# Moving all final norms into the first tile of the last expert of a mixture-of-experts kernel

## The edit

All nine norms, and one of the first tile's own rows, run in the first tile of the last expert. Each further tile of that expert gathers its own rows from `sum_rows`, adds its `yrow`, norms them and stores them by two indirect transfers, one into each output. `x_rows{i}` and `x1_back{i}` become one semaphore, `tile_loaded{i}`. Own rows get buffers of their own in MIX.

```diff
-        EARLY = 5
-        NORMS = list(range(EARLY)) + [NT, NT - 1] + list(range(EARLY, NT - 1))
-        LAST_AT = EARLY
+        OWN_AT = 5
+        NORMS = list(range(OWN_AT)) + [NT] + list(range(OWN_AT, NT))
...
         def norm_row(k):
-            return (xg if NORMS[k] == NT else x1c[NORMS[k]])[0:norm_rows(k)]
+            return (own_rows[0] if NORMS[k] == NT else x1c[NORMS[k]])[0:norm_rows(k)]
         def normed(k):
-            b = 2 if k % 2 == 0 else 0
-            return PS[0:norm_rows(k), b:b + 2, :].rearrange("p b n -> p (b n)")
+            return PS[0:norm_rows(k), 2:4, :].rearrange("p b n -> p (b n)")
...
-        def expert_tiles(eng, tile):
+        def expert_tiles(eng, tile, last_expert):
...
                 one(e, True)
-            one(NE - 1, None)
+
+            first, last = first_last(eng, NE - 1)
+            last_expert(first, None)
+            with eng.If(first < last):
+                with eng.Fori(0, last - first) as j:
+                    last_expert(nc.s_assert_within(first + 1 + j, 1, MAXT - 1, skip_runtime_bounds_check_because=
+                                                   "first + 1 + j is at most the expert's last tile"), j)
...
             sp.wait_ge(S("sums_ready"), 1)
-            for i in NORMS:
-                if i == NT:
-                    sp.wait_ge(S("last_summed"), 16)
-                    continue
+            for i in range(NT):
                 M = rows_of(i)
-                sp.dma_start(x1c[i][0:M], acc_dram[i * P:i * P + M, :]).then_inc(S(f"x1_back{i}"), 16)
+                sp.dma_start(x1c[i][0:M], acc_dram[i * P:i * P + M, :]).then_inc(S(f"tile_loaded{i}"), 16)
             for k, i in enumerate(NORMS):
...
                     sp.dma_start(ys if i == NT - 1 else yp[i * P:(i + 1) * P, :], x1c[i][0:rows_of(i)]
-                                 ).then_inc(S("early_stored" if i < EARLY else "stored"), 16)
-            sp.wait_ge(S("early_stored"), 16 * EARLY)
-            sp.wait_ge(S("stored"), 16 * (NT - EARLY))
-            sp.wait_ge(S("last_stored"), 16)
+                                 ).then_inc(S("early_stored"), 16)
+            sp.wait_ge(S("early_stored"), 16 * NT)
...
-            def finish_last(t):
-                pool.wait_ge(S("y_stored"), 16 * t + 16)
-                pool.tensor_copy(scat, table[:, ds(t, 1)]).then_inc(S("scatter_index"), 1)
-                pool.wait_ge(S("scatter_index"), t + 1)
-                pool.tensor_tensor(carrier[:, 2:3], epsc, epsc, ALU.add).then_inc(S("sums_ready"), 1)
-                pool.wait_ge(S("rows_in"), 16 * t + 32)
-                pool.wait_ge(S("gates_in"), t + 2)
+            def gather_own(t, h, j=None):
+                pool.tensor_copy(own_at[h].bitcast(U32), table[:, ds(t, 1)]).then_inc(S("own_index"), 1)
+                pool.wait_ge(S("own_index"), 1 if h == 0 else 2 * j + 3)
+                pool.tensor_tensor(own_at_sample[h].bitcast(I32), own_at[h].bitcast(I32), before_sample, ALU.add
+                                   ).then_inc(S("own_index"), 1)
+
+            def own_sums(h):
+                pool.indirect_dma_start(own_rows[h], None, acc_dram,
+                                        bass.IndirectOffsetOnAxis(ap=own_at[h].bitcast(U32), axis=0),
+                                        bounds_check=TOK - 1, oob_is_err=False).then_inc(S("own_rows_in"), 16)
+
+            def store_own(h):
+                for out, at, n in ((yp, own_at[h], SEQ), (ys, own_at_sample[h], NS)):
+                    pool.indirect_dma_start(out, bass.IndirectOffsetOnAxis(ap=at.bitcast(U32), axis=0), own_rows[h], None,
+                                            bounds_check=n - 1, oob_is_err=False).then_inc(S("own_stored"), 16)
+
+            def next_rows(t):
+                pool.wait_ge(S("xe_turned"), t + 2)
+                gather(t + 2)
+                pool.wait_ge(S("rows_in"), 16 * t + 48)
+                pool.wait_ge(S("gate_rows_in"), 16 * t + 48)
+                keep_gates(t + 2)
+                index(t + 3)
+
+            def last_expert(t, j):
+                if j is None:
+                    gather_own(t, 0)
+                    pool.wait_ge(S("y_stored"), 16 * t + 16)
+                    pool.tensor_tensor(carrier[:, 2:3], epsc, epsc, ALU.add).then_inc(S("sums_ready"), 1)
+                    pool.wait_ge(S("sums_ready"), 1)
+                    pool.wait_ge(S("own_index"), 2)
+                    wait_lo(pool, NE - 1, 4)
+                    own_sums(0)
+                    next_rows(t)
+                    pool.wait_ge(S("ln2_rows"), 32)
+                    for k in range(NT + 1):
+                        add_shift(k)
+                    pool.wait_ge(S("out_ready"), NT + 1)
+                    pool.wait_ge(S("early_stored"), 16 * NT)
+                    store_own(0)
+                    pool.wait_ge(S("own_stored"), 32)
+                    return
+                gather_own(t, 1, j)
+                pool.wait_ge(S("own_index"), 2 * j + 4)
+                pool.tensor_tensor(carrier[:, 2:3], epsc, epsc, ALU.add)
+                own_sums(1)
+                next_rows(t)
+                pool.wait_ge(S("own_ready"), j + 1)
                 pool.tensor_tensor(carrier[:, 3:4], epsc, epsc, ALU.add)
-                pool.indirect_dma_start(xg, None, acc_dram, bass.IndirectOffsetOnAxis(ap=scat, axis=0),
-                                        bounds_check=TOK - 1, oob_is_err=False
-                                        ).then_inc(S("last_rows"), 16)
-                pool.wait_ge(S("ln2_rows"), 32)
-                add_shift(0)
-                for i in range(EARLY):
-                    pool.wait_ge(S(f"x1_back{i}"), 16)
-                pool.wait_ge(S("last_rows"), 16)
-                pool.wait_ge(S("y_copied"), t + 2)
-                pool.tensor_tensor(carrier[:, 4:5], epsc, epsc, ALU.add)
-                pool.indirect_dma_start(acc_dram, bass.IndirectOffsetOnAxis(ap=scat, axis=0), yrow, None,
-                                        compute_op=ALU.add).then_inc(S("last_summed"), 16)
+                store_own(1)
+                pool.wait_ge(S("own_stored"), 32 * j + 64)
             def tile(t, e, last):
-                if last is None:
-                    finish_last(t)
-                    return
                 pool.wait_ge(S("xe_turned"), t + 2)
...
                 index(t + 3)
-            pool.wait_ge(S("counts_ready"), 2)
-            _first, last = first_last(pool, NE - 1)
-            expert_tiles(pool, tile)
-
-
-            for k in range(1, NT + 1 - 2):
-                add_shift(k)
-            pool.wait_ge(S("out_ready"), LAST_AT + 1)
-            pool.wait_ge(S("early_stored"), 16 * EARLY)
-            pool.indirect_dma_start(yp, bass.IndirectOffsetOnAxis(ap=scat, axis=0), xg, None,
-                                    bounds_check=EARLY * P - 1, oob_is_err=False).then_inc(S("last_stored"), 16)
+            expert_tiles(pool, tile, last_expert)
...
-            def y_copy(t, e):
+            def y_copy(t, e, j=None):
                 act.wait_ge(S("unit_used"), 6 * t + 6)
-                act.wait_ge(S("y_stored"), 16 * t + 16)
+                if j is None:
+                    act.wait_ge(S("y_stored"), 16 * t + 16)
+                else:
+                    act.wait_ge(S("own_added"), j + 1)
                 act.wait_ge(S("gates_in"), t + 1)
...
             def norms_last(t, e):
-                act.wait_ge(S("hidden"), 2 * t + 2)
                 act.activation(warm, epso, ACT.Sqrt).then_inc(S("tail_warm"), 1)
...
                     act.wait_ge(S("norm2"), 2 * (k + 1))
-                    if k >= 2:
-                        act.wait_ge(S("out_scaled"), k - 1)
+                    if k >= 1:
+                        act.wait_ge(S("out_scaled"), k)
                     act.activation(normed(k), r, ACT.Identity, bias=nmr[q][0:M], scale=rstd[q][0:M]
...
                 act.activation(hid[:, 256:512], bank(1)[:, 0:256], ACT.Silu).then_inc(S("silu_done"), 1)
-                if last is not None:
-                    xe_hi(t + 1)
+                xe_hi(t + 1)
                 act.wait_ge(S("hid_turned"), 2 * t + 2)
...
                 if last is None:
-                    norms_last(t, e)
                     return
...
                         hi_unit(e + 1, u)
+
+            def last_expert(t, j):
+                tile(t, NE - 1, None)
+                if j is None:
+                    norms_last(t, NE - 1)
+                    return
+                y_copy(t, NE - 1, j)
+                act.wait_ge(S("own_stats"), j + 1)
+                act.activation(sd[2], mv[2][:, 1:2], ACT.Sqrt, bias=epso).then_inc(S("own_dev"), 1)
+                act.wait_ge(S("own_scales"), 2 * j + 2)
+                act.activation(own_rows[1], own_rows[1], ACT.Identity, bias=nmr[2], scale=rstd[2]
+                               ).then_inc(S("own_normed"), 1)
             act.wait_ge(S("tail_eps"), 1)
-            expert_tiles(act, tile)
```

(71 more changed lines are left out.)

## What the kernel has to compute

```python
def hier_moe(x, w_rg, b_rg, w_re, b_re, w_gate, w_up, w_down):
    ...
    expert_id = g_idx[:, None] * EXPERTS_PER_GROUP + top_i
    gate = jnp.sum(jax.nn.one_hot(expert_id, N_EXPERTS, dtype=jnp.float32) * top_w[..., None], axis=1).astype(x.dtype)
    y = jnp.zeros_like(xt)
    for e in range(N_EXPERTS):
        h = jax.nn.silu(xt @ w_gate[e]) * (xt @ w_up[e])
        y = y + gate[:, e:e + 1] * (h @ w_down[e])
    return y.reshape(Bsz, T, D)

x = layer_norm(DEEPNORM_ALPHA * x + m, ln1_g[l], ln1_b[l])
x = layer_norm(DEEPNORM_ALPHA * x + hier_moe(x, ...), ln2_g[l], ln2_b[l])
```

## Where the time went without the edit

| what | before |
|---|---|
| median time of 3 runs | 891.27 us (889.16 to 891.5) |
| span of the profiled execution | 888.4 us |
| TensorE matmul busy | 819.6 us, 92% |
| VectorE busy | 593.0 us, 67% |
| ScalarE busy | 442.0 us, 50% |
| GpSimd busy | 353.3 us, 40% |
| share of the chain that ended last | PE 83%, DVE 9%, DMA 5% |

### Its profile

The page is one execution under the profiler, slowest core; times in us unless marked ns, Lnnn a source line. Parts: engine busy times, 40 slices in busy tenths (PEclk is TensorE's granted clock), DMA queues, the critical chain, the costliest instruction groups (busy, mean ns, idle before and its releaser), DMA issues.

```text
span 888.4 us, 12833 instructions
## 1 busy us (share of the span) xinstructions
PE 819.6 (92%) x4258; PEld 712.6 (80%) x4259; DVE 593.0 (67%) x737; ACT 442.0 (50%) x495; POOL 353.3 (40%) x315
## 2 busy tenths in 40 slices
PE   6999999999999999389999999999999999999930
PEld 6999999998788886278887878888888888888820
DVE  4099999966675564899888983139821541956287
ACT  5211232546632222538898884248923543857143
POOL 1423564472000000057765554236632442655354
PEclk9999999999999999589999999999999999999975
DMA  8211111103547321759999998239982473892466
GB/s 293 55 48 47 48 47 48 34 14 115 217 181 284 131 95 78 163 223 361 390 384 376 370 392 311 47 62 357 391 270 40 128 268 60 291 374 45 93 194 239
DMA packets 61502, 167.96 MB, mean 189 GB/s; under 512 B 8531, under 2 KB 27183, under 8 KB 57382
## 3 DMA queue, kind: packets, MB, share of 16 engines
q1 hardware_dynamic: 52406, 144.64, 44.2%
q0 software_dynamic: 9072, 23.01, 12.0%
HBM read 145.01 MB, written 28.83 MB: 196 GB/s over the span
## 4 chain that ended last, share of the span: by engine, by line
PE 83%; DVE 9%; DMA 5%; issue 2%; ACT 1%; SPq 0%; ACTq 0%; DVEq 0%
PE PS L1655 29%; PE PS L1408 20%; PE PS L1672 14%; PE PS L1587 10%; PE PS L1386 5%; DMA RAW<-in_w_up 4%; PE PS L1558 2%; DVE C L1160 2%; PE PS L1435 1%; PE PS L1475 1%; DVE BIG L344 1%; DVE RAW L1325 1%; PE PS L1539 1%; DVE BIG L403 1%; DMA F<-in_x_prompt 1%
## 5 line engine op out<-in xcount | busy, mean ns | idle before, releaser
L1655 PE MATMUL PS<-BIG,TH 128*128 128x512 f32 x1248 | 296.1, 393 | 1.7 <-issue 1.7
L1655 PEld LDWEIGHTS PS<-BIG,TH 128*128 128x128 f32 x1248 | 233.5, 189 | 49.6 <-issue 1.8
L1408 PE MATMUL PS<-BIG,WD 128*128 128x352 f32 x1080 | 177.3, 325 | 0.0
L1408 PEld LDWEIGHTS PS<-BIG,WD 128*128 128x128 f32 x1080 | 174.9, 188 | 0.9
L344 DVE TENSOR_TENSOR BIG<-RAW,BIG 128x2048 fp32r<-128x2048 f32 x64 | 145.0, 2288 | 21.9 <-ACT BIG L978 21.9
L1672 PE MATMUL PS<-WD,TH 128*128 128x512 f32 x624 | 155.7, 399 | 3.1 <-DVE TH L1362 3.1
L1672 PEld LDWEIGHTS PS<-WD,TH 128*128 128x128 f32 x624 | 113.6, 189 | 25.6 <-issue 3.2
L978 ACT ACTIVATE BIG<-RAW 128x2048 fp32r<-128x2048 f32 x64 | 119.2, 1908 | 18.4 <-PE PS L1587 7.9
L296 DVE SCALAR_TENSOR_TENSOR PS<-RAW,C,PS 128x512 f32<-128x512 f32 x174 | 115.3, 742 | 0.0
L1587 PE MATMUL PS<-BIG,WD 128*128 128x512 f32 (+1 forms) x432 | 100.6, 392 | 1.8 <-DVE BIG L403 1.8
L1587 PEld LDWEIGHTS PS<-BIG,WD 128*128 128x128 f32 (+1 forms) x432 | 76.7, 179 | 22.6 <-issue 1.3
(11 more groups left out here) (216 smaller groups left out, 878.6 us busy)
## 6 DMA issues: line engine op xcount, KB each, us to landing
RAW<-in_w_gate SPq DMA_DIRECT2D x64, 512.0 KB, 6.6
RAW<-in_w_up SPq DMA_DIRECT2D x64, 512.0 KB, 10.7
MIX<-in_w_down SPq DMA_DIRECT2D x32, 1024.0 KB, 11.0
F<-in_w_in SPq DMA_DIRECT2D x17, 512.0 KB, 4.0
F<-in_x_prompt SPq DMA_DIRECT2D x10, 512.0 KB, 4.7
x_rows<-F SPq DMA_DIRECT2D x9, 512.0 KB, 2.7
sum_rows<-F SPq DMA_DIRECT2D x9, 512.0 KB, 3.6
RAW<-in_w_out SPq DMA_DIRECT2D x4, 1024.0 KB, 6.3
```

The source lines that it names most:

```text
L1408: mm = pe.matmul(bank(3 * q + g, GRP), win[:, q, ws, c, :], xT[:, xs_, c, g * GRP:(g + 1) * GRP], start=(c == 0 and ws + xs_ == 0), stop=( ...
L1655: mm = pe.matmul(bank(h), xe[:, xs_, c, :], w, start=(c == 0 and xs_ + ws == 0), stop=(c == KD - 1 and xs_ == 1))
```

## A guess before measuring

It took the kernel's end to be bound by ten norms on VectorE and ScalarE. Norms to 867, TensorE 868 + 9 + 7 = 884, then own rows, table load and stores to 899, 902 as a run's time; 901 with overlap, range 893 to 909.

## Measured

New time over old: 1.0145, so slower.

The changed kernel takes 903.99 us (median of 4 runs, 902.56 to 905.45), the kernel before 891.05 us (median of 4, 889.16 to 891.5): ratio 1.0145, with a 95% interval of 1.0126 to 1.0164. It is slower by about 13 us. The profiled execution spans 900.6 us against 888.4.

What follows compares the result with a forecast made beforehand.

Steps and rivals of the forecast that it cites:

- Program order: Last expert: ScalarE and VectorE keep program order, so the second tile's silu waits behind all ten norms.
- Start and end of the norms: First tile of the last expert: norms begin at 832.3, 15.7 us earlier, and end near 867.
- The clock: Second tile's TensorE work after the idle stretch: it meets the 1.2 GHz level, which adds about 7 us.
- GpSimd's chain: Last shift, plain stores landed, own store landed, new gather: ends near 882 and stays just below.
- The table load: In the serial handling of the second tile's own rows: one table load of 1.3 us.
- TensorE's stretch: Second tile, transposes to last matmul: from 868, 9 us plus 7 for the clock, to 884.
- the norms' end: Last of the ten norms in the first tile: ends near 867.
- the sign: Whole kernel: slower, chance 0.89, against 0.06 for faster and 0.05 for the same.

## Looking back

### Why the prediction was right, and where its terms were not

The forecast was 901 us (893 to 909), slower. The kernel takes 903.99 us against 891.05, ratio 1.0145 (1.0126 to 1.0164).

**The main cause.** The second tile of the last expert is queued behind all ten norms, and GpSimd's stores and final drain come behind that tile. The norms now begin 16.0 us earlier (831.98 instead of 847.95), but the second tile of the last expert is worked off behind them. From the last norm's scale to the end of the span there are 34.9 us, where there were 5.7. The parts of the 34.9, in order: silu and product 1.0; TensorE from the transposes to its last matmul 10.2; scaling 1.4; a wait for the gathered rows 2.4; the own rows' norm and shift 7.4; two indirect stores 3.2 and their landing 1.6; GpSimd's final drain 7.5; the closing hand-shake 0.2.

**Program order: right.** The forecast said that the second tile's silu waits behind all ten norms, since ScalarE and VectorE keep their order. It did: it ran at 865.75, and TensorE had stood for 23.15 us. With four of the ten norms left out (and their rows not stored) the kernel took 891.19 us, 12.8 less: 11.4 from the norms' own pitch of 2.84 us, and the rest about what the wait for the gathered rows had been, which was gone. With the second tile's work moved between the third and fourth norm (and its rows gathered early), the own rows were ready at 880.4 instead of 888.1.

**Start and end of the norms: right.** Forecast 832.3 and 867, measured 831.98 and 865.7. The first tile's add took 3.26 us instead of the 4.30 it took before.

**The clock: right in kind, wrong in size.** The forecast added 7 us because TensorE would meet the 1.2 GHz level, and doubled the whole stretch for it. The granted clock was 0.50 at 867 to 870 us, and 1.00 again within the same tile. With filler matmuls that left TensorE idle for only 1.2 us (and the second tile's rows gathered early), the clock stayed at 1.00 and the stretch took 8.53 us, instead of 10.24 in the changed kernel and 10.69 with the early gather but no filler: the price is 1.7 to 2.2 us. The Trainium skill, "TensorE: Matmul & The Clock Gate", section "Part 1: The HAM clock gate (the 'warmup' mystery)", describes such a gate, which idle time closes and activity opens; the trace agrees in both directions, at 0.50 after the idle stretch and at 1.00 again some 4 us after work resumed.

**GpSimd's chain: placed just below, in fact just above.** The forecast had the last plain stores, the first own store and the new gather end near 882, under `yrow`'s 885. They ended at 880.68, but `yrow` was ready at 878.28. Gathering the rows early made the add follow `yrow` at once. That kernel took 903.14 us, ratio 1.0145 (1.0122 to 1.0169), and its norms were 1.8 us longer in the trace: the hand-over shows the gain, the time does not.

**The table load: no cost where it was counted.** 1.3 us were added for the load before the own rows' square root. It ran at 878.31, while VectorE was still waiting for its rows. Another, which the sum left out, ran at 864.46 in front of the second tile's silu and is on the path with what VectorE then waited for that silu, 0.48 us. The Trainium skill, "ScalarE activation tables: per-element evaluation and per-set limits", section "What a function is on this engine", puts one load between two functions of different sets; the trace has it at each change, 1.28 us.

**The drain: missed.** Nothing in the sum stood for what GpSimd does after its last transfer. It takes 7.5 us, and it is on the path because the changed kernel ends with GpSimd's stores. In the kernel before it lasted until 887.8, hidden behind plain stores that landed at the same time. With that kernel's indirect store alone delayed to the end, it took 895.85 us against 889.5, and its span ended 7.1 us after the issue although all stores had landed 5.3 us earlier. With the changed kernel's second own store made a plain transfer of another queue to a scratch tensor, so that the output lacks these rows, it took 895.27 us.

**So the total was right by cancellation.** TensorE's stretch was put at 16 us and took 10.2, so it was 5.8 too high, nearly all of it the clock; the table load was 1.3 too high and the norms' end 1.3. The gather's wait of 2.4 and the drain of 7.5 were not in the sum. So 899 us for the span met 900.6. The forecast then took a run's time as 3 us above the span; where both are on record for the same run of the changed kernel they are 1.6 to 2.0 us apart, and the 3 sets a median of several runs against the span of one. What carried the sign was sound, and that the figure fell within 3 us was luck.

**Rival causes.** The clock alone is 1.7 to 2.2 us, the gather's wait under 2.4, and contention in the norms is not more than before (33.7 us against 34.7). Order and drain are the bulk, and they are not independent: with the order mended but the stores left as they are, the kernel took 901.38 us, since GpSimd's stores, each behind the landing of the one before, and its drain then set the end. A version for a last expert of two tiles took 885.17 us against 890.51, ratio 0.9949 (0.9929 to 0.9969). It mends both: it works the second tile off between the norms, norms six tiles early and reads the other three after both tiles' sums, and issues GpSimd's last stores before the last norms are through. So the idle time that the change goes for is worth something where the second tile is not queued behind the norms and GpSimd ends early. A version of this for any number of tiles was not tried.

### What to carry to other kernels

When work is moved ahead into idle time, ask what stands behind it in program order on the same engine: here ten norms were started 16 us earlier, and a tile that TensorE had half finished waited 23 us for them. Count the end of a program per engine, not only to the last landing: let the engine with the longest drain, here GpSimd with some 7.2 us, have its last work that much before the end. And a queue keeps order too: in one version a store that was ready stood behind a wait for later sums, and moving it ahead, with two further mends that were not measured apart, took 10 us off.

### What the runs showed of the hardware that was not expected

- GpSimd's drain at the program's end finished 7.1 to 7.2 us after its last work where it followed at once, whether that was an indirect store (880.6 to 887.8 in the kernel before) or an ordinary add (885.3 to 892.5 and 874.4 to 881.6 in two versions that end GpSimd's work with a shift), and lasted 7.2 to 7.6 us where it began after a wait. The drains of ScalarE and VectorE took 1.0 to 1.2 us, TensorE's about 2.9 to 3.2. The Trainium skill, "VectorE: DVE Perf Modes", section "The DRAIN you can't avoid", gives about 12 ns for the drains that the runtime puts around a kernel, on all engines; the drains here stand at a line of the kernel's own program, and only Sync's, 7 to 79 ns, come near that, so that figure does not cover them. What the engine does in that time no run shows.
- VectorE's add of 128x1024 with both inputs in SBUF took 1.20 to 1.23 us with GpSimd idle or where it began first, and 1.65 to 4.73 us where a shift of GpSimd was already running. In each of five traces it then ended 1.1 us after the shifts that stood without a gap had ended (for example 864.79 and 865.89 in the kernel before, 847.82 and 848.90 in the changed one), so it waited them out. A shift that began 0.15 us behind such an add took 3.25 us instead of 2.34. The Trainium skill, "SBUF — State Buffer", section "SBUF: two separate sides", has the two engines take turns on a shared port for whole instructions; the traces agree.
- The granted clock was still 1.00 through a gap of 3.3 us between matmuls and fell within a microsecond behind it; behind a gap of 1.2 us it stayed at 1.00. That is one trace each.
